# Two of the last weight pieces of a mixture-of-experts kernel as 16 transfers of 8 rows each

**Profiler page.** One profiled execution on the slowest core, in us unless ns is written; L12 is line 12 of the kernel. 1 busy time (PEld: TensorE's weight loads), 2 busy tenths in 40 slices (PEclk: granted clock), 3 DMA queues, 4 the chain that ended last, 5 costly groups with the idle time before them and its releaser, 6 DMA issues.

```text
span 1070.3 us, 19738 instructions
## 1 busy us (share of the span) xinstructions
PE 1035.5 (97%) x8614; PEld 670.8 (63%) x8614; DVE 326.8 (31%) x622; ACT 312.7 (29%) x576; POOL 223.3 (21%) x310
## 2 busy tenths in 40 slices
PE   7999999999999999999999989999999989999986
PEld 6888888888888888654554534544553643563531
DVE  4795654454556954501012011011011001011003
ACT  7768744343477685100000000000000100000012
POOL 9987200000049772432001000001000000000000
PEclk9999999999999999999999999999999999999999
DMA  9652985542624588999999999999999999999993
GB/s 300 193 187 90 341 307 183 203 165 58 197 65 145 201 319 335 382 410 420 424 426 423 425 426 423 426 425 421 426 423 427 424 425 426 425 426 424 429 423 136
DMA packets 64826, 351.46 MB, mean 328 GB/s; under 512 B 8242, under 2 KB 22808, under 8 KB 44384
## 3 DMA queue, kind: packets, MB, share of 16 engines
q1 hardware_dynamic: 61504, 344.15, 79.9%
q0 software_dynamic: 2912, 5.20, 1.7%
q10 hardware_dynamic: 320, 0.79, 0.2%
HBM read 347.73 MB, written 2.88 MB: 328 GB/s over the span
## 4 chain that ended last, share of the span: by engine, by line
PE 77%; DMA 14%; ACT 3%; DVE 2%; POOL 2%; issue 1%; SPq 1%; POOLq 0%; DVEq 0%
PE bank L2904 28%; PE bank L2942 11%; PE bank L2357 4%; PE bank L2358 4%; PE bank L2359 4%; DMA low_raw<-in_moe_w_down_dram 4%; DMA low_raw<-in_moe_w_gate_dram 4%; DMA wide_slots<-in_moe_w_gate_dram 3%; PE bank L2474 2%; PE bank L2476 2%; PE bank L2377 2%; PE bank L2376 2%; PE bank L2375 2%; PE bank L2475 2%; PE bank L2331 2%; PE bank L2332 2%
## 5 line engine op out<-in xcount | busy, mean ns | idle before, releaser
L2904 PE MATMUL bank<-ring,spare 128*32 128x512 f32 (+5 forms) x2402 | 244.5, 462 | 4.3 <-DMA ring<-in_moe_w_up_dram 4.3
L2904 PEld LDWEIGHTS bank<-ring,spare 128*32 128x32 f32 (+1 forms) x2402 | 136.4, 117 | 101.5 <-issue 68.0
L2198 DVE TENSOR_TENSOR act_out<-bank,act_out 128x512 f32<-128x512 f32 (+3 forms) x36 | 19.2, 562 | 387.3 <-PE bank L2904 387.1
L1164 ACT ACTIVATE high<-ring 128x2048 fp32r<-128x2048 f32 (+2 forms) x62 | 117.0, 1893 | 68.7 <-PE bank L2359 41.8
L976 POOL TENSOR_TENSOR low<-ring,high 128x512 fp32r<-128x512 f32 (+1 forms) x67 | 84.7, 1296 | 198.3 <-ACT high L1164 196.9
L1666 DVE TENSOR_TENSOR low<-ring,high 128x2048 fp32r<-128x2048 f32 (+2 forms) x38 | 85.6, 2256 | 55.0 <-ACT high L1164 52.4
L2904 PE MATMUL bank<-wide_slots,spare 128*32 128x512 f32 (+5 forms) x872 | 92.4, 476 | 2.1 <-DMA wide_slots<-in_moe_w_gate_dram 1.0
L2942 PE MATMUL bank<-ring,hidT 128*32 128x512 f32 x992 | 83.4, 487 | 0.0
L2904 PE MATMUL bank<-low_raw,spare 128*32 128x512 f32 (+5 forms) x742 | 77.5, 465 | 1.7 <-DMA low_raw<-in_moe_w_gate_dram 1.1
L2904 PEld LDWEIGHTS bank<-wide_slots,spare 128*32 128x32 f32 (+1 forms) x872 | 49.9, 116 | 38.9 <-issue 29.7
L1145 POOL MEMSET xrows<- 128x768 f32 (+1 forms) x7 | 4.9, 700 | 324.9 <-DVE spare L2182 324.9
(11 more groups left out here) (453 smaller groups left out, 1519.4 us busy)
## 6 DMA issues: line engine op xcount, KB each, us to landing
ring<-in_moe_w_down_dram SPq DMA_DIRECT2D x23, 2048.0 KB, 32.0
ring<-in_moe_w_gate_dram SPq DMA_DIRECT2D x23, 2048.0 KB, 32.1
ring<-in_moe_w_up_dram SPq DMA_DIRECT2D x22, 2048.0 KB, 29.7
wide_slots<-in_moe_w_up_dram SPq DMA_DIRECT2D x11, 2048.0 KB, 31.8
ring<-in_w_in_dram SPq DMA_DIRECT2D x36, 512.0 KB, 5.5
low_raw<-in_moe_w_gate_dram SPq DMA_DIRECT2D x7, 2048.0 KB, 32.0
ring<-in_moe_w_gate_dram SPq DMA_DIRECT2D x12, 1024.0 KB, 7.1
wide_slots<-in_moe_w_down_dram SPq DMA_DIRECT2D x6, 2048.0 KB, 32.0
```

What stands on the lines that cost most here:

```text
L1164: act.activation(high[:, n % SPLIT, 0:width], slot(n)[:, 0:width], ACT.Copy).then_inc(s["high_ready"], 1)
L2904: last = pe.matmul(bank[b][lo:lo + rows, at:at + width], x[:, k, slots:slots + rows], w, start=k == 0 and opens, stop=k == KD - 1 and shuts)
```

**Starting point.**

| | before |
|---|---|
| median of 3 runs | 1071.91 us |
| the profiled execution's own time | 1072.08 us |
| its span in the profile | 1070.3 us |
| TensorE (PE) busy | 1035.5 us, 97% of the span |
| moved by DMA | 351.46 MB, mean 328 GB/s |
| the SyncE queue (q1) | 61504 packets, 344.15 MB |

**Reference program.**

```python
def swiglu(t, w_gate, w_up, w_down):
    return (jax.nn.silu(t @ w_gate) * (t @ w_up)) @ w_down

def moe_ffn(u, router, w_gate, w_up, w_down):
    ...
    top_v, top_e = lax.top_k(logits, TOP_K)          # 2 of 8 experts for each token
    ...
    def expert_block(args):
        xe, e = args
        return swiglu(xe, w_gate[e], w_up[e], w_down[e])
    ...
```

**Modification.** Pieces 261 and 262 are each read by 16 transfers of 8 rows. Each of them adds 16 to the semaphore of the piece, and the sum for which TensorE waits grows accordingly. Rows, bytes, slots and the other pieces stay as they were.

```diff
+BY_ROWS = (261, 262)
+ROWS = 8
...
     count = [landed_early(v) for v in range(DEEP)]
     found = []
-    for _, places, _ in TRANSFERS:
-        count[places[0]] += LANDED
+    for g, places, _ in TRANSFERS:
+        count[places[0]] += LANDED * (P // ROWS if g in BY_ROWS else 1)
         found += [(v, places[0], count[places[0]]) for v in places]
...
                     if isinstance(j, int) and g == N_JOBS * N_FFN - 1:
                         sp.dma_start(dst[:, 0:D], src[:, 0:D]).then_inc(moe_loaded[place_of(j, p)], 16)
                         sp.dma_start(dst[:, D:2 * D], src[:, D:2 * D]).then_inc(s["end_moved"], 16)
+                    elif isinstance(j, int) and g in BY_ROWS:
+                        for q in range(0, P, ROWS):
+                            sp.dma_start(dst[q:q + ROWS, :], src[q:q + ROWS, :]).then_inc(moe_loaded[places[0]], 16)
                     else:
                         sp.dma_start(dst, src).then_inc(moe_loaded[places[0]], 16)
```

**Predicted.** TensorE was taken to work without a gap after 1043.02, bounded by the last half piece: 1054.9 + 4.9 + 3 = 1062.8, matmuls ending at 1064.5 against 1059.3, so 5 us more: 1077 us, range 1071.5 to 1098.

**After the run.** Change in run time: +1.2%.

| | before | after |
|---|---|---|
| median | 1071.88 us (4 runs, 1071.70 to 1072.67) | 1085.19 us (4 runs, 1084.11 to 1086.79) |
| the profiled execution's own time | 1072.08 us | 1084.11 us |
| its span | 1070.3 us | 1082.3 us |
| q1 packets | 61504 | 61728 |
| last transfer waited for before 1050 us: start of the product with it | 1043.02 us | 1047.04 us |

The ratio after to before is 1.0124, with a 95% interval of 1.0112 to 1.0136: 13.3 us slower. Lines of `kernel.py` lie five further down than before: L2941 is the down product that was L2936.

What follows compares the result with a forecast made beforehand.

Steps and rivals of the forecast that it cites:

- nothing is to be gained: From 1043.02 TensorE multiplies without a gap until 1059.3, so an earlier landing of 261 to 263 gains nothing.
- only a late landing of 261 to 263, by over 3 us, can cost time: Piece 261 has 3.6 us to spare; a landing of 261 to 263 later by over about 3 us is paid in full.
- a transfer of 8 rows uses eight engines, one row each: For 261 and 262 this puts 256 KB in place of 128 KB on each of the eight DMA engines.
- the eight are the late half: The eight were taken as the half running late from 1050 to 1052; if early, all lands in time, at 1072 us.
- The 4.9 us for double bytes: Pieces 261 and 262 put double bytes on each of eight engines: 4.9 us more at 26 GB/s.
- 3 us for semaphore writes: Each of the eight engines writes a semaphore after every row, 30 writes more, guessed at 0.1 us each.
- The four matmuls behind the last half piece: After the last half piece lands at 1062.8, four matmuls of 0.43 us end at 1064.5, against 1059.3.
- engines writing eight neighbouring partitions may hinder one another: At twice the 0.31 us for a row, pieces 261 and 262 would cost 10 us more; reason for the long upper range.
- 38 us as an estimate: By the skill page's port of some 27 GB/s, 2 MB in steps of 8 rows could take up to 38 us.

**Why the prediction was wrong: it charged only the pieces that the change touches.**

The main cause of the loss of 13.3 us: while the small transfers by neighbouring rows were written, the busy DMA engines moved 13 GB/s each in place of 26, the engines with ordinary transfers included. So pieces 257 and 258, issued 6 us before the first new transfer, landed 4.0 us late, exactly where TensorE was already waiting, and TensorE's clock fell to half in that wait. That it hangs on the partitions that are written is shown. With 8 transfers a piece of 16 neighbouring rows the kernel took 1080.31 us; with 8 transfers a piece of all 128 rows by 256 values, as many transfers, bytes and semaphore writes, it took 1072.01 us against 1071.94 before. With transfers of 8 rows that lie four partitions apart an engine kept its 26 GB/s for the first 2.5 us, which fits the eight transfers that write the lower half of the partitions, and then fell to 13. I read it so, that an engine collides when it writes partitions that other engines write in their ordinary transfers; no row names an engine or its partitions.

Point by point:

- **That nothing is to be gained, as TensorE works without a gap behind the product with 257 and 258.** The runs agree: when all landed in time, the time was the old one (1072.01 us). No run had an earlier landing.
- **That only a late landing of 261 to 263, by over 3 us, can cost time.** This is the step that failed. It took the last wait, for 257 and 258, as fixed. Being earlier in the queue did not protect them: some engines were ahead and had begun with piece 261 at 1036.4, while the others still carried 257 to 260 and were slowed to half. With both pieces as 8 transfers of 16 rows, the late landing of 257 and 258 (5.3 us) and the clock (2.6 us) were the whole loss.
- **That a transfer of 8 rows uses eight engines, one row each.** Borne out by the packets: the kernel after has 224 more on the SyncE queue, all of 4 bytes, which is 32 x 8 semaphore writes in place of 2 x 16. The Trainium skill, page "DMA: Bandwidth & Descriptors", section "Why a DMA increments its semaphore by 16 and not by 1", says that such a transfer uses as many engines, up to 16, as divide its outermost size, and that each of them writes the semaphore once; the 224 packets agree.
- **That the eight are the late half.** Wrong for most of them. Packets of piece 261 run from 1036.4 on, while packets of 16 KB of earlier pieces run until 1055.3, so most of the eight are early ones. At the end, from 1062 to 1068, the share of busy engines is 0.12 to 0.18, two or three of 16, at 25 GB/s each; the same tail stands in every run with transfers of 8 rows and in neither run whose transfers use 16 engines. I read it as two late engines among the eight, which carry the double bytes. No run isolates that.
- **The 4.9 us for double bytes and 3 us for semaphore writes.** The second is refuted: a packet of 4 bytes took 0.009 us in the kernel before and about 0.02 in the stretch that was slowed, where 0.1 us was put, and 224 more of them, by transfers cut by columns, gave a ratio of 0.9999 (0.9989 to 1.0009), so no loss beyond 1 us. The first has its counterpart in the waits for 261 and 262 (1.15 and 3.06 us), which are absent where 16 engines share the rows; how much of them is double bytes and how much the halved rate, no run separates. The four matmuls behind the last half piece, put at 1.7 us, took 1.2: from their last weight load at 1070.05 to the end of TensorE's work at 1071.25.
- **That engines writing eight neighbouring partitions may hinder one another.** Right in kind, and shown on the side that is written: with the same partitions written from source rows that lie 16 apart the kernel still took 1083.19 us. It stood only as the upper end of the range, as a price of 10 us on 261 and 262 alone. The measured 1085.19 us lie within the range of 1071.5 to 1098, but the change is 13.3 us where 5 were forecast; that the 10 us on top of the forecast come near the measured time is luck, as the largest part was paid for pieces that the sum did not touch.
- **The clock was left out.** TensorE's granted clock was 1.00 (2.4 GHz) until it fell in the wait of 5.20 us, and 0.50 (1.2 GHz) from 1046 to about 1053. The stretch from 1047.04 to 1052.67, 5.63 us, took 2.94 before: 2.7 us.

The sum of the span: 4.0 us for the late landing of 257 and 258, 2.7 for the clock, 0.7 in front of the product with 259, 1.2 in front of that with 261 and 3.2 in front of that with 262; together 11.9 of 12.0 us, before rounding.

The Trainium skill, page "SBUF — State Buffer", section "Door 1: The DMA port swizzle", gives groups of four neighbouring partitions one port, shared with the group 32 further on. It rates a port at about 27 GB/s. The runs agree with it in part: an engine alone moved 26 GB/s, and what is written decides the rate. By the page's map 8 neighbouring partitions lie on two ports, and by the map alone engines that write elsewhere would keep their rate; in the trace every packet was slowed to about the same degree, and none of the 21 packets of 16 KB that started from 1041 to 1044 took less than 1.02 us against 0.61 before. The page's figure of 27 GB/s a port would bring the two pieces to 38 us as an estimate; from their first packet at 1036.4 to 1067.57, when 262 was in use, there were 31 us, and the measurement decides. Why all busy engines slow down together, and to half, stays open.

**What to carry to other kernels.**

Cut a transfer by columns, not by rows, if it has to be cut (here 1072.01 us against 1080.31 with as many transfers): on the reading above, an engine then keeps writing the partitions that it writes in the full transfers around it. When a profile shows half of the DMA engines ahead of the others, a later transfer is on the wires beside earlier ones, so ask which earlier landing it can delay, above all one for which TensorE already waits. Where that wait grew by 1.9 to 4.7 us, the clock that fell in it cost another 1.6 to 2.7 us.

**What the runs showed of the hardware that was not expected.**

- While small transfers by neighbouring rows were written, all packets took about twice their time: 8 KB packets went from 0.31 to 0.61 us, and the 16 KB packets of ordinary transfers, on the same memory, from 0.61 to 1.2 us. The ordinary transfers are slowed as much as the newcomers. The same 8-row transfers left both at 0.31 and 0.61 us from 1038 to 1040 when their rows lay four partitions apart in the lower half of the partitions.
- The busy share of the DMA engines hides this. From 1038 to 1044 it stood at 0.81 to 1.04 with 180 to 274 GB/s, against 0.98 to 1.04 with 410 to 436 before. Read the share and the GB/s together.
- A wait of 1.26 us before the product with 257 left the clock at 1.00; with only piece 262 cut by rows, one of 3.13 us in the same place brought it to 0.50. But the wait of 3.06 us at 1067.57 in the changed kernel left it at 1.00, and one of 2.58 us before the same product, with the eight rows four partitions apart, brought it to 0.50, so the length of the wait alone does not decide.
- SyncE's issue of a small transfer took 0.43 to 1.05 us in most cases where a full one took 0.33, and the issues of the first eight column transfers took 30 us together. In that run none of it cost time: the first half of the last piece was issued at 1048.67 us and still landed in time.
